# Eight of 32 groups of one-hot rows made and scaled by GpSimd

**Profile.** One profiled execution on the slowest core, in us unless ns is written; L12 is line 12 of the kernel. 1 busy time (PEld: TensorE's weight loads), 2 busy tenths in 40 slices (PEclk: granted clock), 3 DMA queues, 4 the chain that ended last, 5 costly groups with the idle time before them and its releaser, 6 DMA issues.

```text
span 4649.2 us, 34164 instructions
## 1 busy us (share of the span) xinstructions
PE 3819.8 (82%) x11856; PEld 1830.3 (39%) x11856; DVE 2873.2 (62%) x3871; ACT 716.5 (15%) x1674; POOL 1524.6 (33%) x1102
## 2 busy tenths in 40 slices
PE   4879989999889899899999896233355799999896
PEld 0333334444344444444444343122344544444342
DVE  2322117988433311277767887999999865666567
ACT  0111001100122210110111011111376400000000
POOL 0000003443433200035442466666665322222223
PEclk8989999999899999999999998566677899999998
DMA  9989998998999978899999999999999799999998
GB/s 373 362 325 337 377 338 334 349 357 355 374 407 409 367 261 318 324 375 384 363 362 394 391 389 385 405 397 407 402 401 382 292 412 386 421 421 421 421 421 340
DMA packets 385255, 1736.82 MB, mean 374 GB/s; under 512 B 26432, under 2 KB 30048, under 8 KB 231248
## 3 DMA queue, kind: packets, MB, share of 16 engines
q0 software_dynamic: 150336, 1079.53, 57.4%
q1 hardware_dynamic: 234768, 655.39, 37.1%
HBM read 1703.00 MB, written 33.13 MB: 373 GB/s over the span
## 4 chain that ended last, share of the span: by engine, by line
PE 35%; DMA 29%; DVE 23%; issue 9%; ACT 1%; POOL 1%; SPq 0%; another core or an unknown queue 0%; DVEq 0%; POOLq 0%; PEldq 0%; ACTq 0%
PE ps L990 27%; DVE big L2384 8%; DMA big<-in_peer_u,sel 6%; DMA big<-in_peer_v,sel 6%; DMA big<-in_w_in 3%; DMA activations<-in_peer_v,sel 3%; DMA activations<-in_peer_u,sel 3%; DMA big<-in_w_ada 2%; PE ps L1091 2%; DVE activations L2425 2%; PE ps L1150 2%; DMA big<-in_peer_v,zone 2%; DMA zone<-in_peer_u,sel 2%; DVE work L1944 1%; PE ps L1128 1%
## 5 line engine op out<-in xcount | busy, mean ns | idle before, releaser
L990 PE MATMUL ps<-big,activations 128*128 128x512 f32 x4032 | 1772.4, 599 | 63.1 <-DMA big<-in_w_in 14.5
L990 PEld LDWEIGHTS ps<-big,activations 128*128 128x128 f32 x4032 | 766.3, 192 | 1051.5 <-issue 979.3
L957 POOL DMA_INDIRECT big<-in_peer_u,sel x224 | 373.5, 1668 | 246.2 <-DVE zt L2384 99.5
L1386 PE MATMUL ps<-ident,big 128*128 128x128 f32 x512 | 99.8, 347 | 357.2 <-DMA big<-in_peer_u,sel 295.3
L2090 DVE CUSTOM_DVE_ANT_0 big<-big 128x2048 f32<-128x2048 f32 x128 | 289.0, 2290 | 41.7 <-DMA big<-in_peer_u,sel 40.2
L2029 DVE SCALAR_TENSOR_TENSOR big<-big,work 128x2048 f32<-128x2048 f32 x115 | 270.5, 2352 | 66.8 <-DMA big<-in_peer_v,sel 64.0
L925 POOL DMA_INDIRECT big<-in_peer_u,sel x128 | 215.2, 1681 | 288.8 <-DVE zone L2090 251.9
L2019 DVE CUSTOM_DVE_ANT_0 big<-big 128x2048 f32<-128x2048 f32 x114 | 260.0, 2290 | 75.7 <-DMA big<-in_peer_u,sel 74.0
L2384 DVE CUSTOM_DVE_ANT_0 big<-big,zone 128x2048 f32<-128x2048 f32 x112 | 251.6, 2282 | 0.5 <-DVE activations L2051 0.2
L2384 DVE CUSTOM_DVE_ANT_0 big<-big,activations 128x2048 f32<-128x2048 f32 x112 | 251.5, 2283 | 0.3
L2425 DVE SCALAR_TENSOR_TENSOR activations<-big,work,activations 128x2048 f32<-128x2048 f32 x75 | 176.3, 2351 | 112.6 <-DMA big<-in_peer_v,sel 111.7
(11 more groups left out here) (289 smaller groups left out, 4891.8 us busy)
## 6 DMA issues: line engine op xcount, KB each, us to landing
big<-in_w_in SPq DMA_DIRECT2D x84, 2048.0 KB, 10.3
big<-in_w_ada SPq DMA_DIRECT2D x48, 2048.0 KB, 12.4
big<-in_w_out SPq DMA_DIRECT2D x24, 2048.0 KB, 11.5
big<-in_peer_w_query SPq DMA_DIRECT2D x24, 2048.0 KB, 9.8
misc<-in_peer_v SPq DMA_DIRECT2D x43, 1024.0 KB, 9.1
zt<-in_peer_v SPq DMA_DIRECT2D x43, 1024.0 KB
zone<-in_peer_v SPq DMA_DIRECT2D x42, 1024.0 KB
big<-in_w_branch_a SPq DMA_DIRECT2D x12, 2048.0 KB, 19.7
```

The costliest lines, as they stand in the source:

```text
L957: pool.indirect_dma_start(u_slot(m), None, eu, bass.IndirectOffsetOnAxis(ap=sel[:, t % 2, k:k + 1], axis=0)).then_inc(u_in[m % UR], 16)
L990: ins = nc.tensor.matmul(bank(bk), acts[:, k, b * P:(b + 1) * P], w[:, n % WS, k], start=(start and k == 0), stop=(stop and k == KT // 2 - 1))
L1386: ins = nc.tensor.transpose(bank(4 + x % 4)[:, (TURNED * i + k) * P:(TURNED * i + k + 1) * P], turned_rows_at[k][:, (2 * j + i) * P:(2 * j ...
```

**Old kernel.**

- median of 3 runs: 4644.76 us (4630.72 to 4646.41)
- span of the profiled execution: 4649.2 us
- busy over the span: PE 82%, VectorE 62%, GpSimd 33%, ScalarE 15%
- builds of the second block (line 1420): the last starts at 3671.3 us
- 3602 to 3675 us: ScalarE waits for VectorE's one-hot rows: 8.5 us in 11 waits
- 3602 to 3675 us: GpSimd waits for VectorE's dot products before a gather: 45.7 us in 12 waits
- 4100 to 4200 us (streaming): busy of 100 us: PE 100.00, VectorE 68.03, GpSimd 27.93; DMA 421 GB/s

**Reference program.**

```python
idx = jnp.take_along_axis(cand_i, pos, axis=-1)      # cand_i = i1 * 128 + i2
...
def block(args):
    xb, ib, wb = args
    u = jnp.take(expert_u, ib, axis=0)
    a = jax.nn.gelu(jnp.einsum('nd,nhkd->nhk', xb, u, preferred_element_type=jnp.float32), approximate=False)
    coef = (a * wb).astype(xb.dtype)
    return jnp.einsum('nhk,nhkd->nd', coef, jnp.take(expert_v, ib, axis=0))
```

**Modification.** Of the second block's groups the 4th, 8th, 12th and so on (`POOLED`, eight in all) are made by GpSimd. For each of a group's four tokens it runs two instructions on 128x128: one compares with `i1` and multiplies with the coefficient at once, the other compares with `i2`. They stand in GpSimd's queue behind the gather that waits for the same dot product as the VectorE passes of that round. VectorE and ScalarE leave these groups out, and TensorE's waits are counted anew.

```diff
+        POOLED = range(3, HOTS, 4)
+
+        def pooled_before(n):
+
+            return len([m for m in POOLED if m < n])
...
+            def pooled_hots(n):
+
+                g, x = HOTS + n, hot(HOTS + n)
+                if n == POOLED[0]:
+                    pool.wait_ge(coef_t_ok, 3)
+                pool.wait_ge(built, g - 2)
+                for t in range(QUAD):
+                    at = n * QUAD + t
+                    coef_at, ids_at = turned_3[1][:, at:at + 1], [turned_3[1][:, (1 + c) * P + at:(1 + c) * P + at + 1] for c in range(2)]
+                    nc.gpsimd.tensor_scalar(x[:, t, 0], iota128[:, :], ids_at[0], coef_at, ALU.is_equal, ALU.mult)
+                    ins = nc.gpsimd.tensor_scalar(x[:, t, 1], iota128[:, :], ids_at[1], None, ALU.is_equal)
+                ins.then_inc(hot_part, 1)
...
+                    if t == 0 and k >= 4:
+                        for n in hots_behind(STEPS_U, k - 3):
+                            if n in POOLED:
+                                pooled_hots(n)
...
-                pe.wait_ge(hot_a, g + 1)
+                if b and n in POOLED:
+                    pe.wait_ge(hot_part, 2 * HOTS + 1 + pooled_before(n) + 1)
+                else:
+                    pe.wait_ge(hot_a, g + 1 - (pooled_before(n) if b else 0))
...
-                if n < HOTS:
-                    sa.wait_ge(hot_ok, n + 1)
+                if n < HOTS and n not in POOLED:
+                    sa.wait_ge(hot_ok, n + 1 - pooled_before(n))
                     hots_scaled(1, n)
...
-                            hots(n)
+                            if n not in POOLED:
+                                hots(n)
```

**Forecast.** VectorE was taken to pace a 62 us stretch; taking turns with GpSimd would raise each four groups from 7.5 us to 9.2 to 10.5 us, 13 to 24 us more over eight rounds: 4663 us, range 4635 to 4685 us.

**Effect.** The edit cost 1.1% of the run time.

The kernel takes 4691.26 us (median of 5 runs, 4684.21 to 4695.84) against 4639.29 us before (5 runs, 4630.72 to 4646.41): 52 us more, a ratio of 1.0109, 95% interval 1.0097 to 1.0121. The profiled execution took 4690.5 us, its span is 4687.7 us.

What follows compares the result with a forecast made beforehand.

Steps and rivals of the forecast that it cites:

- VectorE gives up 9.1 us and this reaches the end: In the 62 us stretch paced by VectorE, eight one-hot passes of 1.13 us go; gained whole if GpSimd runs undisturbed: 4636 us.
- eleven rounds of three groups: VectorE's stretch from 3610 to 3672 us: one dot product and three one-hot groups every 5.62 us, eleven times.
- GpSimd contends with VectorE's two-input passes: In the stretch, GpSimd's gathers take 1.68 us beside busy VectorE, 0.94 us beside idle, pointing to a shared resource.
- An instruction takes 0.35 us, 2.8 us a group: Estimated length of the 64 new GpSimd instructions on 128x128 f32, from nearest rows of 228 and 285 ns.
- the prediction's own sum: Per four groups, 7.5 us before becomes 9.2 to 10.5 us; over eight rounds 13 to 24 us more.
- They take turns, a pass each, 9.2 to 10.5 us a round: Per four groups, VectorE's 6.4 us plus 2.8 us of GpSimd turns is 9.2; pass waits and gathers make up to 10.5.
- waits and gathers together: Waiting out a VectorE pass per turn and 1.3 gathers on GpSimd's queue raise 9.2 us a round up to 10.5 us.
- A delay in this stage reaches the end almost whole: After the stretch DMA moves 421 GB/s to the end, so its delay or gain reaches the end almost whole.

**Why the prediction was wrong.**

The main cause of the loss: GpSimd's new instructions read SBUF, and while VectorE has passes with two SBUF inputs to run they mostly stand still (nine of the eleven that were held up ended only after VectorE had none ready). So in the stage in which the second block's groups are made and built the work of the two engines adds up on the path of the builds instead of running side by side. The number that shows it: with GpSimd writing zeros for 4.3 us a group, reading nothing, the kernel took 4646.65 us, 9 us above the kernel before; with 3.3 us a group of the change's own reading instructions, cut to a quarter of the columns, it took 4677.62 us, 39 us above it, and with the change whole 52 us. The prediction was 4663 us, at most 4685 us; the kernel took 4691.26 us.

- **VectorE gives up 9.1 us and this reaches the end.** Borne out by the times: with all waits and signals of the change but the groups left unmade, the kernel took 4628.54 us, 10 us less than before (6 to 16 us by the interval). The stage itself became only 5.0 us shorter in the profiled execution. (The prediction counted eleven rounds of three groups; there are ten, and a last one of two. Its sum does not depend on that.)
- **GpSimd contends with VectorE's two-input passes.** Right, and readable ahead of the change from the gathers, issued in 1.68 us beside VectorE and 0.94 us without it. With one input of the one-hot passes moved to PSUM a gather beside them took 0.95 us and the stretch of the new instructions, the time that they spend waiting, fell from 29.1 to 18.8 us. The Trainium skill, "SBUF — State Buffer", section "Who interferes with whom", says that a VectorE instruction with two SBUF inputs contends with a GpSimd instruction that reads SBUF, not with one that only writes it; the trace agrees on both counts (a reading instruction of 0.79 us took 6.59 us beside three dot products; zeros of 4.31 us a group beside three dot products were not stretched).
- **An instruction takes 0.35 us, 2.8 us a group.** This step failed. It was taken from instructions without a pointer scalar (0.228 and 0.285 us), and the new ones take 0.79 us with compare and multiply and 0.59 us with the compare, 5.5 us a group. On 32 columns they still take 0.47 and 0.35 us; by my estimate from these two widths about 3.3 and 2.5 ns a column lie on some 0.36 and 0.27 us that do not depend on the columns. The term was mis-sized by 2.7 us a group, 21 us in all; cutting the columns to a quarter took 17.7 us of work away and 13.6 us off the time. With 5.5 us in the place of 2.8 us the prediction's own sum gives 35 to 46 us, and the stage grew by 54.5 us.
- **They take turns, a pass each, 9.2 to 10.5 us a round.** This step failed too. The gathers that it was read from did take a turn behind a single pass (one took from 3660.88 to 3662.56 us in the kernel before, while VectorE ran without a gap); the new instructions mostly did not, and waited until VectorE's passes ran out, in one case over three dot products (6.59 us). For waits and gathers together the sum allowed up to 1.3 us a round without working it out, and 1.3 gathers at 1.68 us are 2.2 us already; the waits alone came to 29 us over eight groups, 3.6 us each. And the sum put the hand-over at nothing: when GpSimd is done, TensorE builds one group (2.1 us) or two (3.8 us) before the next buffer is free. Per round of four groups the measured 117.9 / 8 = 14.7 us are VectorE's 6.4, GpSimd's 5.5 and a remainder of 2.8 us that fits the hand-over (up to 1.4 us of it, by the estimate in the last section, is TensorE's lower clock). With instructions of 3.3 us a group the remainder is nearly the same: 101.2 / 8 = 12.6 = 6.4 + 3.3 + 2.9. With zeros of 4.3 us a group, which read nothing, the round took 75.0 / 8 = 9.4 us, less than 6.4 + 4.3: that work did overlap.
- **A delay in this stage reaches the end almost whole.** Right: the stage grew by 54.5 us in the profiled executions, the median by 52 us.

How much is exclusion, how much length: above the 58.4 us that the stage takes with the groups unmade, zeros of 17.9 us in all added 3.8 us and zeros of 34.5 us added 16.6 us. Between these two each further us of zeros cost 0.77 us; at 0.77 to 1 us, 44 us without reading would add some 24 to 26 us by my estimate; the change added 59.5 us. By that estimate the remaining 34 us or so go to the exclusion. Two runs side by side give 26 us: the stage took 101.2 us with 26.3 us of reading instructions and 75.0 us with 34.5 us of zeros. Both figures can include what TensorE's lower granted clock adds behind the longer waits (0.69 of full speed in the stage of the change and in that of the 26.3 us of reading instructions, 0.78 with the zeros), which was not separated by a run.

**What to carry to other kernels.**

In this kernel work on GpSimd ran beside VectorE only where it read nothing from SBUF or where VectorE's passes had at most one input there; look first at what VectorE runs at that time, and at whether GpSimd's own instructions already take longer when it is busy. Where the bottleneck engine runs two-input passes back to back, GpSimd's reads get their time mostly in that engine's idle gaps: giving GpSimd eight of 32 groups took 9 us off VectorE and made this kernel 52 us slower. Price a GpSimd instruction by one with the same operands: with pointer scalars, nearly half of its 0.79 and 0.59 us did not depend on the columns, by the estimate above.

**What the hardware showed unexpectedly.**

- VectorE, running back to back, mostly keeps a reading GpSimd instruction out over several passes (6.59 us for one that takes 0.79 us) and is itself hardly slowed: its one-hot passes took 1.23 to 1.24 us on average, 1.40 us at most, against 1.22 us before.
- The issue of a gather by GpSimd depends on VectorE's inputs too: 1.68 us beside passes with two SBUF inputs, 0.95 us beside passes with one input in PSUM. But it got in behind one pass, where the new instructions mostly waited for all.
- The granted TensorE clock of the stage fell from 0.85 to 0.69 of full speed; TensorE was busy 49 of 118 us there, before 42 of 63 us. The build of one group behind a wait for GpSimd took 2.08 us at a granted clock of 0.50 (the lower level, 1.2 GHz), after TensorE had been idle for 7 to 9 us; before, a build at 1.00 (2.4 GHz) took 1.16 us. The eight stretches of building behind such waits came to 25 us at a granted clock of 0.50 to 0.58, three of one group and five of two; at 1.16 us for one and 2.05 us for two, as the trace with the groups unmade has them at full speed, they would be 13.7 us. So by my estimate up to 11 us of the 54.5 us are the lower clock that the waits for GpSimd brought about. The first eight row products after the stage took 6.03 us, at a granted clock of 0.60, where they had taken 3.70 us at 1.00.
